# Sparse attention: who scales the probabilities and who copies the transposed blocks

**Trace summary.** How to read it: one execution, slowest core, us unless ns; L and a number is a source line. 1 busy time by engine, 2 the same in 40 slices (tenths; PEclk the granted TensorE clock), 3 DMA queues, 4 the chain that set the end, 5 groups by cost and what they waited for, 6 DMA issues and landing times. The chain is left out here.

```text
span 2671.7 us, 33669 instructions
## 1 busy us (share of the span) xinstructions
PE 2525.4 (95%) x13581; PEld 1987.1 (74%) x13581; DVE 1474.9 (55%) x2202; ACT 998.2 (37%) x1412; POOL 332.4 (12%) x187
## 2 busy tenths in 40 slices
PE   8999999999999999999999999998999798989984
PEld 7777788888887778888888787777778565765542
DVE  4564456544646535545545765775864787455413
ACT  4246533322333555322222433333521487322112
POOL 0000004521500000135513000001000000001110
PEclk9999999999999999999999999999999798989997
DMA  4221233443322212424443234444343002369996
GB/s 154 81 72 56 64 114 124 143 143 115 114 87 83 64 51 76 142 95 142 142 142 95 79 85 142 134 135 142 112 156 119 16 1 80 97 255 378 423 425 251
DMA packets 265027, 355.99 MB, mean 133 GB/s; under 512 B 33444, under 2 KB 238756, under 8 KB 252196
## 3 DMA queue, kind: packets, MB, share of 16 engines
q1 hardware_dynamic: 256452, 333.30, 36.8%
q0 software_dynamic: 8320, 20.46, 2.1%
q10 hardware_dynamic: 96, 0.02, 0.0%
HBM read 337.38 MB, written 24.19 MB: 135 GB/s over the span
## 5 line engine op out<-in xcount | busy, mean ns | idle before, releaser
L211 PE MATMUL ps<-h_hi,w_hi 128*128 128x512 f32 (+1 forms) x1736 | 697.6, 402 | 22.0 <-DVE room L880 4.4
L213 PE MATMUL ps<-h_hi,w_lo 128*128 128x512 f32 (+1 forms) x1736 | 679.9, 392 | 0.0
L212 PE MATMUL ps<-h_lo,w_hi 128*128 128x512 f32 (+1 forms) x1736 | 679.5, 391 | 0.0
L188 ACT ACTIVATE w_hi<-w_raw 128x2048 fp32r<-128x2048 f32 (+1 forms) x168 | 316.8, 1885 | 742.0 <-PE ps L213 727.7
L193 DVE TENSOR_TENSOR w_lo<-w_raw,w_hi 128x2048 fp32r<-128x2048 f32 (+1 forms) x168 | 392.9, 2338 | 177.7 <-ACT w_hi L188 177.6
L211 PEld LDWEIGHTS ps<-h_hi,w_hi 128*128 128x128 f32 (+1 forms) x1736 | 328.2, 189 | 102.3 <-issue 35.5
L212 PEld LDWEIGHTS ps<-h_lo,w_hi 128*128 128x128 f32 (+1 forms) x1736 | 328.3, 189 | 70.0 <-issue 4.1
L213 PEld LDWEIGHTS ps<-h_hi,w_lo 128*128 128x128 f32 (+1 forms) x1736 | 327.5, 189 | 70.6
L211 PE MATMUL ps<-merged_hi,w_hi 128*128 128x512 f32 x640 | 249.8, 390 | 0.0
L213 PE MATMUL ps<-merged_hi,w_lo 128*128 128x512 f32 x640 | 249.1, 389 | 0.0
L212 PE MATMUL ps<-merged_lo,w_hi 128*128 128x512 f32 x640 | 249.0, 389 | 0.0
(11 more groups left out here) (490 smaller groups left out, 3585.7 us busy)
## 6 DMA issues: line engine op xcount, KB each, us to landing
w_raw<-in_w_in SPq DMA_DIRECT2D x268, 256.0 KB, 3.6
w_raw<-in_w_up SPq DMA_DIRECT2D x128, 256.0 KB, 3.4
w_raw<-in_w_down SPq DMA_DIRECT2D x128, 256.0 KB, 3.6
room<-in_w_ada SPq DMA_DIRECT2D x96, 256.0 KB, 6.0
expert_over_w<-in_w_exp_gate SPq DMA_DIRECT2D x10, 1024.0 KB, 20.8
expert_over_w<-in_w_exp_up SPq DMA_DIRECT2D x10, 1024.0 KB, 20.6
expert_over_m<-in_w_exp_down SPq DMA_DIRECT2D x10, 1024.0 KB, 22.6
expert_over_m<-in_w_exp_gate SPq DMA_DIRECT2D x10, 1024.0 KB, 24.1
```

The lines of the kernel that those rows point to most:

```text
L188: act.activation(self.hi[:, q, :, 0:cols], raw[:, q, :, 0:cols], ACT.Copy).then_inc(self.hi_ready, 1)
L211: pe.matmul(out, w[0], x[0], start=start, stop=False)
L212: pe.matmul(out, w[0], x[1], start=False, stop=False)
L213: return pe.matmul(out, w[1], x[0], start=False, stop=stop)
```

**Old kernel.**

| what | value |
|---|---|
| median of 3 runs | 2678.23 us |
| profiled execution's own time | 2673.49 us |
| its span | 2671.7 us |
| TensorE busy in the span | 2525.4 us (95%) |
| VectorE, ScalarE busy | 1474.9 us (55%), 998.2 us (37%) |
| attention stage, first to last transpose | 2109.4 to 2276.0 us |

**Task.**

```python
def _masked_softmax(s, mask):
    s = jnp.where(mask, s.astype(jnp.float32), -1e30)
    m = jnp.max(s, axis=-1, keepdims=True)
    p = jnp.where(mask, jnp.exp(s - m), 0.0)
    return p / jnp.maximum(jnp.sum(p, axis=-1, keepdims=True), 1e-30)
...
        ps = _masked_softmax(ss, mask_s).reshape(b, NSA_QBLOCK, G, R, SEL_TOPK, SEL_BLOCK)
        o_slc = jnp.einsum('bqgrkl,bgqkld->bqgrd', ps, v_g)
...
        pw = _masked_softmax(jnp.einsum('bqgrd,bkgd->bqgrk', qb, kwb) * scale, mask_w)
        o_win = jnp.einsum('bqgrk,bkgd->bqgrd', pw, vwb)
        return gb[..., 0:1] * o_cmp + gb[..., 1:2] * o_slc + gb[..., 2:3] * o_win
```

**Modification.** VectorE no longer multiplies the reciprocal by the gate in an operation of its own. It scales the probabilities of both heads, each in one operation with two per-row factors (reciprocal and gate); before, it scaled the even head, and ScalarE the odd head. ScalarE copies the transposed blocks of both heads in one operation; before, it copied the even head's, and VectorE the odd head's. The transposes of the even head wait for its scaling alone.

```diff
                 def turn(n):
-                    pe.wait_ge(even_scaled, n + 1)
-                    pe.wait_ge(odd_scaled, n + 1)
                     for e in range(2):
+                        pe.wait_ge(scaled, 2 * n + e + 1)
                         for j in range(b + 1):
                             mm = pe.transpose(bank(n, e)[:, j * P:(j + 1) * P], p[:, n % 3, e, j * P:(j + 1) * P], self.c("ident"))
...
                     dve.reciprocal(inv[:, i], den[:, i]).then_inc(inverse, 1)
                     dve.wait_ge(inverse, n + 1)
...
-                    dve.tensor_tensor(inv[:, i], inv[:, i], gate, ALU.mult).then_inc(gated, 1)
-                    dve.wait_ge(gated, n + 1)
-                    dve.tensor_scalar(p[:, i, 0, 0:W], p[:, i, 0, 0:W], inv[:, i, 0:1], None, ALU.mult).then_inc(even_scaled, 1)
-
-                def evict(n):
-                    W = (units[steps[n][0]][1] + 1) * P
-                    dve.wait_ge(turned, n + 1)
-                    if n >= 2:
-                        dve.wait_ge(o_ready, n - 1)
-                    dve.tensor_copy(pt[:, n % 2, 1, 0:W], bank(n, 1)[:, 0:W]).then_inc(odd_taken, 1)
+                    for e in range(2):
+                        dve.tensor_scalar(p[:, i, e, 0:W], p[:, i, e, 0:W], inv[:, i, e:e + 1], gate[:, e:e + 1], ALU.mult, ALU.mult).then_inc(scaled, 1)
...
                 for n in range(len(steps)):
-                    evict(n)
                     if n + 1 < len(steps):
                         normalise(n + 1)
...
-                    act.activation(pt[:, n % 2, 0, 0:W], bank(n, 0)[:, 0:W], ACT.Copy).then_inc(even_taken, 1)
-
-                def scale(n):
-                    W, i = (units[steps[n][0]][1] + 1) * P, n % 3
-                    act.wait_ge(gated, n + 1)
-                    act.activation(p[:, i, 1, 0:W], p[:, i, 1, 0:W], ACT.Copy, scale=inv[:, i, 1:2]).then_inc(odd_scaled, 1)
+                    act.activation(pt[:, n % 2, :, 0:W], self.ps[:, 2 * (n % 3):2 * (n % 3) + 2, 0:W], ACT.Copy).then_inc(taken, 1)
...
                     evict(n)
-                    if n + 1 < len(steps):
-                        scale(n + 1)
```

More of the change, by code:

```diff
@@ L2673, in nsa_attention @@
             sem, clear = self.stages.open("nsa", st)
-            masked, s_ready, maxed, expd, inverse, gated, even_scaled, odd_scaled, turned, even_taken, odd_taken, o_ready, o_hi, o_lo = (sem(x) for x in (
-                "masked", "s_ready", "maxed", "expd", "inverse", "gated", "even_scaled", "odd_scaled", "turned", "even_taken", "odd_taken",
-                "o_ready", "o_hi", "o_lo"))
+            masked, s_ready, maxed, expd, inverse, scaled, turned, taken, o_ready, o_hi, o_lo = (sem(x) for x in (
+                "masked", "s_ready", "maxed", "expd", "inverse", "scaled", "turned", "taken", "o_ready", "o_hi", "o_lo"))
             sb = lambda nm, s: st.enter_context(nc.sbuf_tensor(nm, s, F32))
@@ L2709, in scores @@
                     if n >= 3:
-                        pe.wait_ge(even_taken, n - 2)
-                        pe.wait_ge(odd_taken, n - 2)
+                        pe.wait_ge(taken, n - 2)
                     for e, rows in enumerate(halves):
@@ L2728, in values @@
                     g, b = units[u]
-                    pe.wait_ge(even_taken, n + 1)
-                    pe.wait_ge(odd_taken, n + 1)
+                    pe.wait_ge(taken, n + 1)
                     if u >= 2:
@@ L2842, in _ @@
                 exps(0)
-                scale(0)
                 for n in range(len(steps)):
```

**Estimate beforehand.** The prediction took TensorE to bound W = 512 and a VectorE-ScalarE ring 384, 256 and 128. Sixteen steps each added 3 + 4 + 3 us, and 0 to 2 at 128, together 10 to 12: 2688 us, range 2680 to 2694.

**Effect.** The edit hardly moved the run time (+0.22%).

The changed kernel took 2682.53 us, the median of 20 runs (2677.86 to 2687.11), and the kernel before, on the same chip, 2677.05 us (20 runs, 2673.08 to 2680.57). The ratio is 1.0022, 95% interval 1.0016 to 1.0028: slower by 5.9 us, between 4.3 and 7.5 (the two medians lie 5.5 us apart). The forecast was 2688 us in a range of 2680 to 2694, slower, with +10 to 12 us.

What follows compares the result with a forecast made beforehand.

Steps and rivals of the forecast that it cites:

- The likeliest case: Whole program: slower, 2688 us, range 2680 to 2694; chance of slower by over 0.2%: 0.76.
- a ring between VectorE and ScalarE: Attention steps at 384, 256 and 128: reciprocal, gate, scaling, next maximum, two exponentials, next reciprocal; 2.25 us at 256.
- off the ring: Odd head's copy on VectorE ends behind the exponentials, its scaling on ScalarE before the next maximum; only the gate's 0.20 us goes.
- The price of a scaling with two factors: Each scaling on VectorE: 0.46 us from start to start at 512 against 0.40 with one factor; 0.06 more at every width.
- The steps at the full clock: Reciprocal to maximum: +0.12 us at 128, +0.19 at 256, +0.26 at 384; at 512 a ring of about 3.4 us.
- The sum, 10 to 12 us: Sixteen steps at each width: 3 + 4 + 3 us, and 0 to 2 at 128.
- the 0 to 2: Loss in us at 128, where the last steps, at a lower clock, wait for the turned block and its copy.
- The other side: Ring of transposes, copy, reciprocal, gate, ScalarE's scaling binds; transposes start about 0.3 us earlier, some 2668 us; faster by over 0.2%: 0.07.

**Why the prediction was right on the mechanism and too high on the size.**

The change made the kernel slower by 5.9 us (ratio 1.0022, 1.0016 to 1.0028), because VectorE now scales both heads ahead of the next step's maximum, on a ring that has no slack, a closed chain in which each operation waits for the one ahead of it: reciprocal, scaling, maximum, exponentials on ScalarE, next reciprocal. At W = 384 reciprocal to maximum grew from 0.73 to 0.99 us, and the step, from one reciprocal to the next, from 2.66 to 2.92 us, by the same amount. The likeliest case was slower by over 0.2%; the interval does not settle whether it is more than that, since 1.0020 lies in it.

- **That a ring between VectorE and ScalarE sets the steps of 128 to 384 keys: shown.** With the scalings alone changed, and the copies as before, the steps were those of the changed kernel (1.96, 2.44, 2.92, 3.40 us) and the time was 1.0031 times that of before (1.0020 to 1.0041). With the copy alone changed the steps stayed at 1.84, 2.25 and 2.66 us and the ratio was 0.9993 (0.9984 to 1.0002).
- **That VectorE's copy of the odd head and ScalarE's scaling of it were off the ring: right.** VectorE and ScalarE lost 11.7 and 18.0 us of busy time in the stage and the kernel gained nothing from it; it turned into waits, of ScalarE for the maximum (17.2 to 55.2 us) and of VectorE for the exponentials (2.7 to 47.5 us).
- **The price of a scaling with two factors: right.** It was read from another stage as 0.46 us from start to start at 512, against 0.40. With the gate left out, so that each scaling had one factor, every step fell by 0.12 us, two times 0.06, at each of the four widths. From 128 to 512 elements the second factor is a fixed price and leaves the rate alone. The Trainium skill, "VectorE: DVE Perf Modes", section "The perf-mode tier table", gives tensor_scalar on fp32 in SBUF twice the rate of tensor_tensor. The trace agrees: 128 more elements cost the scaling 0.06 to 0.07 us from start to start (0.20, 0.27, 0.33, 0.40 us), with one factor or two, and a tensor_tensor on fp32 in SBUF 0.13 us (0.69 us long at 512 elements, 1.22 at 1024).
- **The steps at the full clock: right to about 0.01 us.** Forecast +0.12, +0.19 and +0.26 us at 128, 256 and 384, and a ring of 3.4 us at 512; measured 1.96, 2.44, 2.92 and 3.40 us.
- **The sum, 10 to 12 us: too high.** Of the 5.5 us between the forecast of 2688 and the 2682.53 measured, 1.2 are the base: the forecast started from 2678.23 us, the median of three runs, and 20 runs gave 2677.05. And two terms of the stage were mis-sized. At 512, 3 us were forecast and 2.1 came in the first pair of profiles (one of each kernel), 2.7 in the second. The ring's price came there too: from the fourth step on, 13 steps took 2.9 and 3.0 us more. But the first three took 11.32 us before and 10.51 after (10.22 and 9.97 in the second pair), with the clock still at its lower level at the stage's start in all four. At 256, 3 were forecast and 1.7 and 2.4 came: the first step fell from 3.89 to 3.74 us in both pairs, and in the first profile of before one step had taken 3.07 us, with the clock at its lower level, and took 2.44 after. At 384, 3.8 came of 4. At 128 it was 0.4 and -0.1, the lower end of the 0 to 2: late in the stretch at the clock's lower level the steps take 1.97 and 2.40 us in turn in both kernels, because TensorE, slowed, sets them and the change costs nothing there. The stage as a whole lost 8.4 and 9.3 us.
- **That nothing moves outside the stage: open.** The forecast took the stage's loss as the program's. But of some 9 us in the stage, about 3 did not arrive at the end: the medians lie 5.5 us apart, the spans 9.3 in one pair of profiles and 4.6 in the other. Three things bear on it, and none settles it. First, single executions of one kernel differ by more than 3 us, and the two profiled ones of the kernel before were fast ones (2673.49 and 2673.87 us, where the median is 2677.05), so the stage may take longer in its median execution than in these profiles. Second, with the scalings alone changed the loss was 8.3 us (5.4 to 11.0) and with the copy alone -1.9 us (-4.3 to 0.5), so the long copy may give something back, though these intervals do not show it. Third, the clock behind the stage: in the first 10 us from a microsecond behind the last transpose, the granted clock was 0.70 in the profile before and 0.95 in the one after, the lower level having set in 20 us ahead of the last transpose before and 25 ahead after, for 27 us each time. But the same reach of the lower clock behind the last transpose (9.5 us) went with 398.3 us to the end in a profile of the kernel before and with 394.6 in that with the scalings alone. So it is not settled what gives the 3 us back.

One stretch of the first profile of the kernel before near the end of the stage, then two of the changed kernel's, at the end of the stage and from a microsecond behind it (window, length, PE, PEld, DVE, ACT, POOL, clock, DMA share, GB/s):

```profile
2262.00:2274.00 12.00, 12.00 (x70) 7.11 (x68) 7.77 (x48) 8.93 (x35) 0.00 (x0) 0.50 0.00 1
...
2277.00:2287.00 10.00, 10.00 (x58) 5.79 (x54) 6.05 (x32) 5.86 (x25) 0.00 (x0) 0.50 0.00 0
2288.30:2298.30 10.00, 8.16 (x43) 6.57 (x40) 0.69 (x1) 6.22 (x9) 0.00 (x0) 0.95 0.61 182
```

At the end of the stage the clock stands at 0.50, half of full speed (1.2 of 2.4 GHz), and TensorE fills 12.00 of 12.00 us before and 10.00 of 10.00 us after: that is where the longer ring costs nothing.

- **The other side, that the ring over TensorE (transposes, copy, scaling) binds and the kernel gets faster: not so.** With the copy alone moved to ScalarE, VectorE had no copy ahead of its reciprocal, and the steps at the full clock stayed as they were. Such a ring does lie close, though. When the odd head's scaling was put behind the next maximum, the step at 128 fell from 1.96 to 1.70 us, but at 384 it stayed at 2.93 and at 512 it rose to 3.59: the late scaling delays the transposes, these the scores, and these the next maximum. The kernel then took 0.9999 times the time of before (0.9990 to 1.0008).

**What to carry to other kernels.**

Where two engines hand a step back and forth, cost a change by the distance from one instruction of the ring to the next, not by busy time: an operation that runs on the other engine in the shadow of the ring is free, and moved into the ring it costs its whole start-to-start distance. Fusing a tiny operation into a wide one saves only its issue distance (0.20 us here), and pays for it with every further operation that the fusion draws into the ring (0.26 to 0.46 us). Before an operation is put later in an engine's order to shorten one ring, follow what waits for it round the next one.

**What the runs showed of the hardware that was not expected.**

TensorE's clock fell to its lower level near the end of the stage, at another step in each profile of the kernels before and after (at 2255.7 and 2259.4 us before, 2262.0 and 2267.5 after), behind steps of 256 and 128 keys, between whose matmuls TensorE waited: from 2244 to 2255 us it was busy 7.93 and 7.78 of 11.00 us in the two profiles of before. The stage also began at the lower level (up to 2115.8 and 2112.7 us before), and in one profile the clock fell to it for 3.4 us among the steps of 256. Two executions of one kernel thus differ by 2.4 us in this stage (166.5 and 164.2) with the same steps at the full clock. The time of the whole program goes with the clock too: of the 24 executions of the kernel before that stood beside the experiments, the 11 with a mean granted clock of 0.970 or less took 2678.48 us in the median, the 13 others 2674.93, so two executions of the unchanged kernel can lie as far apart as the change moves it.
